# Weights in host-made contiguous blocks, one block of small constants, and more zero matmuls at the start, in a hybrid decoder layer on eight cores

### Which function is being tuned?

```python
h = rms_norm(x, g_pre_mix)
proj = h @ w_in                      # 1024 x 3072
rq, rk, rv, rg, aq, ak, av = jnp.split(proj, split_idx, axis=-1)
ret = retention_branch(rq, rk, rv, rg, positions)      # 8 heads, decaying state, GroupNorm, * silu(rg)
att = dilated_attention_branch(aq, ak, av, positions)  # 8 heads x 64, windows (128,1), (512,4), (2048,16)
mix = jnp.concatenate([ret, att], axis=-1) @ w_out
x = x + rms_norm(mix, g_post_mix)
h = rms_norm(x, g_pre_ffn)
f = (silu(h @ w_gate) * (h @ w_up)) @ w_down
x = x + rms_norm(f, g_post_ffn)
```

### What does the change do?

The host lays every weight out in blocks, one for each load, in the order in which the load writes them: partition by partition, one unbroken stretch for each partition. Gate and up columns of a unit stand in one block, so that a half of a feed-forward panel is one load in place of two. The gains, positions, frequencies, key decay and identity, formerly five loads on five semaphores, are one block of 128 x 296 words, loaded first on ScalarE's queue and awaited once. The zero matmuls ahead of the first product become nine, and one more follows each of the first three tiles of the first q chunk. The scratch buffers keep their order, with the big ones begun at a fixed address.

```diff
+FIRSTS = (2 * KT, CHUNKS, FREQS, HIST * RET_HEADS, P)
...
     def panel_src(p, half):
...
         if p < P_OUT:
-            col, n = {P_Q: (AQ, W), P_K: (AK, W), ...}[p]
-            return [(0, n, D["w_in"][rows, col:col + n])]
-        if p < P_FFN:
-            return [(0, 512, D["w_out"][rows, (p - P_OUT) * 512:(p - P_OUT + 1) * 512])]
-        u = slice((p - P_FFN) * FW, (p - P_FFN + 1) * FW)
-        return [(0, FW, D["w_gate"][rows, u]), (FW, FW, D["w_up"][rows, u])]
+            return D[PANEL_NAMES[p]][half]
+        return D["out_halves"][2 * (p - P_OUT) + half] if p < P_FFN else D["ffn_halves"][2 * (p - P_FFN) + half]
...
-                for at, cols, src in panel_src(n // 2, n % 2):
-                    sp.dma_start(raw_of(n)[:, :, at:at + cols], src.rearrange("(k p) n -> p k n", p=P)).then_inc(raw_signal(n)[0], 16)
+                sp.dma_start(raw_of(n)[:, :, 0:width(n // 2)], panel_src(n // 2, n % 2)).then_inc(raw_signal(n)[0], 16)
...
                 sp.dma_start(raw_of(2 * p + k // 4)[:, k % 4:k % 4 + PIECE[p], :],
-                             D["w_in"][k * P:(k + PIECE[p]) * P, col:col + W].rearrange("(k p) n -> p k n", p=P)).then_inc(tiles_loaded[p][at], 16)
+                             D[PANEL_NAMES[p]][at]).then_inc(tiles_loaded[p][at], 16)
...
-            sp.dma_start(ident[:], D["ident"]).then_inc(S["consts"], 16)
             load_xT(2)
-            sp.dma_start(k_decay[:], D["k_decay"]).then_inc(S["decay_in"], 16)
...
-                sp.dma_start(down_raw[:, j % 2], D["w_down"][j * FW:(j + 1) * FW, :].rearrange("(f p) n -> p f n", p=P)).then_inc(down_loaded[j % 2], 16)
+                sp.dma_start(down_raw[:, j % 2], D["down"][j]).then_inc(down_loaded[j % 2], 16)
...
                     last = products(ps[:, bank, :], ..., [k], k == 0, k == KT - 1)
+                    if (i, p) == (0, P_Q) and k < 3:
+                        zeros(1)
...
-            for _ in range(6):
-                nc.tensor.matmul(ps[:, 5, 0:OWN], qz[:, 0, 0, 0:P], qz[:, 0, 0, :], start=True, stop=True)
+            def zeros(n):
+                for _ in range(n):
+                    nc.tensor.matmul(ps[:, 5, 0:OWN], qz[:, 0, 0, 0:P], qz[:, 0, 0, :], start=True, stop=True)
+
+            zeros(9)
...
-            act.dma_start(gain_cols[:], D["gain_cols"]).then_inc(S["gain_in"], 16)
-            act.dma_start(pos[:], D["positions"]).then_inc(S["tables"], 16)
-            act.dma_start(freq[:], D["freq"].broadcast_to([P, FREQS])).then_inc(S["tables"], 16)
+            act.dma_start(firsts[:], D["firsts"]).then_inc(S["firsts_in"], 16)
             first_high(0, 0)
-            act.wait_ge(S["gain_in"], 16)
+            act.wait_ge(S["firsts_in"], 16)
...
+    def tiles(w, k):
+        return w.reshape(w.shape[0] // (k * P), k, P, w.shape[1]).transpose(0, 2, 1, 3)
+
+    laid = {PANEL_NAMES[p]: tiles(w_in[:, at:at + n], k) for p, (at, n, k) in cols.items()}
+    laid["out_halves"] = np.concatenate([tiles(w_out[:, n:n + 512], 4) for n in (0, 512)])
+    both = [np.concatenate([w[:, u * FW:(u + 1) * FW] for w in (w_gate, w_up)], 1) for u in range(UNITS)]
+    laid["ffn_halves"] = np.concatenate([tiles(w, 4) for w in both])
+    laid["down"] = tiles(w_down, 2)
```

More of the change, by code:

```diff
@@ L51 @@
 FAR_CHUNKS = NEAR0 // P
+FIRSTS = (2 * KT, CHUNKS, FREQS, HIST * RET_HEADS, P)
 P_Q, P_K, P_V, P_R, P_RQK, P_RV, P_GATE, P_OUT, P_FFN = 0, 1, 2, 3, 4, 5, 6, 7, 9
 PANELS = P_FFN + UNITS
+PANEL_NAMES = {P_Q: "q_tiles", P_K: "k_tiles", P_V: "v_tiles", P_R: "r_halves", P_RQK: "rqk_halves", P_RV: "rv_halves", P_GATE: "gate_halves"}
 def turns_parts():
@@ L94, in build_program @@
     begin = lambda name: place[name][0]
-    ident, ssq, rstd, minus_half, quarter, gain_cols, stat, raw, ring0, ring1 = row(
-        (nc.sbuf_base + 31) // 32 * 32, ("ident", [P], F32), ("ssq", [CHUNKS], F32), ("rstd", [CHUNKS], F32), ("minus_half", [CHUNKS], F32),
-        ("quarter", [1], F32), ("gain_cols", [2, KT], F32), ("stat", [12, 16], F32), ("raw", [2, KT // 2, 512], F32),
+    firsts, ssq, rstd, minus_half, quarter, stat, raw, ring0, ring1 = row(
+        (nc.sbuf_base + 31) // 32 * 32, ("firsts", [sum(FIRSTS)], F32), ("ssq", [CHUNKS], F32), ("rstd", [CHUNKS], F32), ("minus_half", [CHUNKS], F32),
+        ("quarter", [1], F32), ("stat", [12, 16], F32), ("raw", [2, KT // 2, 512], F32),
@@ L100, in build_program @@
         ("ring0", [2, KT, 512], F32R), ("ring1", [2, KT, 512], F32R))
-    (ret_w, hT_own, cosT, sinT, freq, pos, posf, k_decay, qz, head_cols, q_decay, far_mask, pair_mask, near_out, kT, v_near, xin, xT, hrow, hT, krow,
-     small, k_out, kd_split, probT) = row(
+    (ret_w, hT_own, cosT, sinT, posf, qz, head_cols, q_decay, far_mask, pair_mask) = row(
         after("ring1"), ("ret_w", [2, KT, RQK], F32R), ("hT_own", [2, KT, OWN], F32R), ("cosT", [CHUNKS, 2 * FREQS], F32),
[L105 to L108, removed]
+        ("sinT", [CHUNKS, 2 * FREQS], F32), ("posf", [CHUNKS], F32), ("qz", [HEADS // 2, 2, OWN], F32),
+        ("head_cols", [4 * RET_DV], F32), ("q_decay", [OWN_CHUNKS, RET_HEADS], F32), ("far_mask", [FAR], F32), ("pair_mask", [2], F32))
@@ L109, in build_program @@
+    same_line = begin("cosT") + 16896
+    near_out, kT, v_near, xin, xT, hrow, hT, krow, small, k_out, kd_split, probT = row(
+        same_line, ("near_out", [OWN_CHUNKS, W], F32), ("kT", [HEADS // 2, NEAR], F32), ("v_near", [NEAR_CHUNKS, W], F32),
         ("xin", [2, DM], F32), ("xT", [2, KT, P], F32), ("hrow", [2, DM], F32R), ("hT", [2, 2, KT, P], F32R), ("krow", [W], F32), ("small", [3, RQK], F32),
         ("k_out", [HEADS // 2, P], F32), ("kd_split", [2, RQK], F32R), ("probT", [2, NEAR_CHUNKS, P], F32))
+    starts = [sum(FIRSTS[:n]) for n in range(len(FIRSTS) + 1)]
@@ L111, in build_program @@
+    gain_cols, pos, freq, k_decay, ident = (firsts[:, b:e] for b, e in zip(starts, starts[1:]))
+    gain_cols = gain_cols.rearrange("p (g k) -> p g k", k=KT)
+    pos = pos.bitcast(I32)
+    k_decay = k_decay.rearrange("p (c h) -> p c h", h=RET_HEADS)
     qrow = sb("qrow", [P, OWN_CHUNKS, W], F32, begin("hrow"))
@@ L154, in build_program @@
     PIECE = {P_Q: 1, P_K: 2, P_V: 2}
-    sem_names = """consts post_in gain_in warm half_hi half_lo tables decay_in pool_step angles_done tables_done dve_step act_step
+    sem_names = """firsts_in post_in warm half_hi half_lo pool_step angles_done tables_done dve_step act_step
         x_sum x_mean x_root hT_hi hT_lo
@@ L210, in panel_src @@
     def panel_src(p, half):
-        rows = slice(half * DM // 2, (half + 1) * DM // 2)
         if p < P_OUT:
-            col, n = {P_Q: (AQ, W), P_K: (AK, W), P_V: (AV, W), P_R: (RK, RQK), P_RQK: (RQ, 2 * RQK), P_RV: (RV, W), P_GATE: (RG, W)}[p]
-            return [(0, n, D["w_in"][rows, col:col + n])]
-        if p < P_FFN:
-            return [(0, 512, D["w_out"][rows, (p - P_OUT) * 512:(p - P_OUT + 1) * 512])]
-        u = slice((p - P_FFN) * FW, (p - P_FFN + 1) * FW)
-        return [(0, FW, D["w_gate"][rows, u]), (FW, FW, D["w_up"][rows, u])]
+            return D[PANEL_NAMES[p]][half]
+        return D["out_halves"][2 * (p - P_OUT) + half] if p < P_FFN else D["ffn_halves"][2 * (p - P_FFN) + half]
     def raw_of(n):
@@ L223, in raw_signal @@
     def raw_signal(n):
-        dmas = lambda m: len(panel_src(m // 2, m % 2))
         if n // 2 in raw_elsewhere:
-            return raw_loaded[n // 2][n % 2], 16 * dmas(n)
-        return raw_loaded[None][n % 2], 16 * sum(dmas(m) for m in range(n % 2, n + 1, 2) if m // 2 not in raw_elsewhere and m // 2 not in PIECE)
+            return raw_loaded[n // 2][n % 2], 16
+        return raw_loaded[None][n % 2], 16 * sum(m // 2 not in raw_elsewhere and m // 2 not in PIECE for m in range(n % 2, n + 1, 2))
     def tile_done(p, k):
@@ L308, in load_tiles @@
                 k = at * PIECE[p]
-                col = {P_Q: AQ, P_K: AK, P_V: AV}[p]
                 sp.dma_start(raw_of(2 * p + k // 4)[:, k % 4:k % 4 + PIECE[p], :],
-                             D["w_in"][k * P:(k + PIECE[p]) * P, col:col + W].rearrange("(k p) n -> p k n", p=P)).then_inc(tiles_loaded[p][at], 16)
+                             D[PANEL_NAMES[p]][at]).then_inc(tiles_loaded[p][at], 16)
             load_first_xT(0, 0)
@@ L447, in turn_four @@
                 for t in range(4):
-                    last = nc.tensor.transpose(ps[:, bank, t * P:(t + 1) * P], src[:, t * P:(t + 1) * P], ident[:])
+                    last = nc.tensor.transpose(ps[:, bank, t * P:(t + 1) * P], src[:, t * P:(t + 1) * P], ident)
                 last.then_inc(S[signal], 1)
@@ L522, in near @@
                     pe.wait_ge(S["oT_done"], n)
-                    nc.tensor.transpose(ps[:, X + 1, 0:P], near_oT[:], ident[:]).then_inc(S["near_back"], 1)
+                    nc.tensor.transpose(ps[:, X + 1, 0:P], near_oT[:], ident).then_inc(S["near_back"], 1)
                 if kind == 3 and n < PAIRS:
@@ L526, in near @@
                     for j in range(4):
```

(49 more changed lines are left out.)

### What does the profiler show before the change?

How to read it: one execution, slowest core, us unless ns; L and a number is a source line. 1 busy time by engine, 2 the same in 40 slices (tenths; PEclk the granted TensorE clock), 3 DMA queues, 4 the chain that set the end, 5 groups by cost and what they waited for, 6 DMA issues and landing times.

```text
span 624.1 us, 8365 instructions; the slowest of 8 cores (617.7 to 624.1 us)
## 1 busy us (share of the span) xinstructions
PE 603.0 (97%) x3284; PEld 491.1 (79%) x3284; DVE 316.6 (51%) x617; ACT 278.6 (45%) x443; POOL 29.3 (5%) x35
## 2 busy tenths in 40 slices
PE   6999999999999999999999999799999999999995
PEld 4888888788778778778888887688888888888884
DVE  4884333332442443343357764857865555555424
ACT  4776333443434343344246342247844455555322
POOL 0000000000000000000000004410000000000000
PEclk7999999999999999999999997899999999999999
DMA  7971131012131221211465938469566665555201
GB/s 184 334 235 67 67 119 67 35 59 95 52 101 51 77 77 53 100 51 56 122 212 196 258 86 244 159 190 313 196 212 203 200 200 184 181 165 185 100 0 67
DMA packets 53381, 86.61 MB, mean 139 GB/s; under 512 B 5600, under 2 KB 34528, under 8 KB 53088
## 3 DMA queue, kind: packets, MB, share of 16 engines
q1 hardware_dynamic: 52912, 86.07, 43.3%
q10 hardware_dynamic: 432, 0.03, 0.0%
HBM read 79.25 MB, written 6.83 MB: 138 GB/s over the span
## 4 chain that ended last, share of the span: by engine, by line
PE 90%; DMA 5%; DVE 2%; issue 1%; ACT 1%; SPq 1%; POOLq 0%; POOL 0%; DVEq 0%
PE ps L441 74%; PE ps L481 6%; DMA raw<-in_w_in 4%; PE ps L448 2%; PE ps L518 2%; PE ps L502 1%; DMA v_far<-v_rows 1%; PE ps L776 1%; PE ps L507 1%; PE ps L542 1%; PE ps L527 1%; ACT ring L820 1%; PE ps L699 1%; PE ps L536 0%; DVE stat L1438 0%
## 5 line engine op out<-in xcount | busy, mean ns | idle before, releaser
L441 PE MATMUL ps<-ring,hT 128*128 128x512 f32 x672 | 167.8, 400 | 0.0
L441 PEld LDWEIGHTS ps<-ring,hT 128*128 128x128 f32 x672 | 122.5, 188 | 35.4 <-issue 8.8
L441 PE MATMUL ps<-ring,h2T 128*128 128x512 f32 x528 | 124.7, 392 | 0.3 <-DVE h2T L1515 0.3
L441 PEld LDWEIGHTS ps<-ring,h2T 128*128 128x128 f32 x528 | 98.2, 188 | 20.5 <-DVE h2T L1515 0.5
L441 PE MATMUL ps<-ring,hT_own 128*128 128x512 f32 x288 | 75.6, 423 | 4.7 <-DVE ring L1266 4.7
L820 ACT ACTIVATE ring<-raw,gain_cols 128x512 fp32r<-128x512 f32 x104 | 66.8, 714 | 17.1 <-DMA raw<-in_w_in 17.1
L441 PEld LDWEIGHTS ps<-ring,hT_own 128*128 128x128 f32 x288 | 57.9, 205 | 19.1 <-issue 3.9
L1193 DVE SCALAR_TENSOR_TENSOR ring<-raw,gain_cols,ring 128x512 fp32r<-128x512 f32 x96 | 65.5, 745 | 2.4 <-ACT ring L820 2.3
L441 PE MATMUL ps<-down_w,aT 128*128 128x512 f32 x264 | 62.1, 390 | 0.0
L441 PEld LDWEIGHTS ps<-down_w,aT 128*128 128x128 f32 x264 | 49.4, 188 | 10.7 <-DVE aT L1551 0.5
L1137 ACT ACTIVATE silu<-ps,rstd 128x256 f32<-128x256 f32 x22 | 10.4, 474 | 85.2 <-PE ps L441 82.1
(11 more groups left out here) (198 smaller groups left out, 648.4 us busy)
## 6 DMA issues: line engine op xcount, KB each, us to landing
down_raw<-in_w_down SPq DMA_DIRECT2D x11, 1024.0 KB, 8.9
raw<-in_w_gate SPq DMA_DIRECT2D x20, 512.0 KB, 5.1
raw<-in_w_up SPq DMA_DIRECT2D x20, 512.0 KB, 6.9
xin<-in_x SPq DMA_DIRECT2D x16, 512.0 KB, 3.9
xT<-in_xT SPq DMA_DIRECT2D x14, 512.0 KB, 3.4
raw<-in_w_in SPq DMA_DIRECT2D x4, 1024.0 KB, 9.5
raw<-in_w_out SPq DMA_DIRECT2D x4, 1024.0 KB, 6.9
v_rows<-v_out SPq DMA_DIRECT2D x10, 256.0 KB, 2.1
```

Source lines behind the costliest of these rows:

```text
L441: last = nc.tensor.matmul(dst, stationary(s, k), moving(m, k), start=start and k == ks[0] and n == 0, stop=stop and k == ks[-1] and n == 2)
```

### How fast was the old version?

| what | before |
|---|---|
| device time, median of 3 (lowest to highest) | 628.73 us (627.77 to 629.29) |
| the profiled execution's own time | 626.12 us |
| its span, slowest core (core 7); core 1; core 5 | 624.1 us; 617.7 us; 623.7 us |
| TensorE (PE) busy, share of the span, core 7 | 603.0 us, 97% |
| VectorE (DVE), ScalarE (ACT), GpSimd (POOL) busy | 51%, 45%, 5% |
| granted clock, 0 to 20 us: core 7; core 5; core 1 | 0.74; 0.91; 1.00 |
| granted clock, 20 to 100 us, all cores | 1.00 |
| zero matmuls (L570), core 7; core 1 | 1.19 to 5.48 us; 1.19 to 6.68 us, 12 records each |
| DMA, core 7, 8 to 12 us; 14 to 16 us | 131 GB/s, share 0.86; 366 GB/s, share 1.02 |
| packets of the execution | 53381, 86.61 MB; 34528 under 2 KB |

### What was expected?

TensorE, 97% busy, was taken to bound the kernel. With up to 4.3 us won on core 7 and about 3 on core 5, the slowest core's win was taken as 4 us: 624.7 us, range 620.5 to 628.3.

### What happened to the run time?

New time over old: 0.9932, so faster.

The kernel after takes 624.85 us (median of 13 executions, 623.28 to 628.26) against 629.02 us before: ratio 0.9932, 95% interval 0.9913 to 0.9951, or 4.2 us less. The profiled execution took 628.26 us; its slowest core, core 1, has a span of 626.2 us, the others 616.6 to 622.1 us. It is the longest of the 13, so it is read by its stretches and not by its span. On the means the change is worth 4.3 us (629.36 to 625.06).

What follows compares the result with a forecast made beforehand.

Steps and rivals of the forecast that it cites:

- The feed-forward part gains nothing: Feed-forward part: 72 matmuls follow at 227 ns without waiting on a load, so larger packets and saved issues buy nothing.
- The start, "up to 4.3 us" on core 7: Start on core 7: 2.3 us from matmuls at full clock and 2.0 us from an earlier start, up to 4.3 us.
- the term for core 5: Start on core 5: it loses only about 1 us there; with the gate panel's load it wins about 3 us.
- The forecast for the slowest core: Core 5 at 623.7 us against core 7's 624.1: the slowest core wins 3 to 4.5 us, taken as 4.
- The gate panel's load, "may take most of that wait away": Retention, core 5: loading the gate panel from one block may remove most of PE's 2.5 us wait for rv.
- The way to the slower side: Start: constants delay tiles by 0.8 us, zero matmuls end after the tiles; 630.5 us; slower by over 0.2%: 0.07.

### Why the time was right and half of its reasons were not

The forecast was 624.7 us, from a win at the start and a win at one load in the middle; measured were 624.85 us. That the two agree is luck: a large term that the forecast did not have came in where two of its terms were too large.

**The main cause, which the forecast missed: the addresses of the buffers in SBUF.** The merged constants moved the weight rings by 608 bytes, and the fixed address at which the change begins its big buffers moved hT, the activations of the history, by 1056. With only these addresses changed (and three small constants placed ahead of the rings for it) the kernel took 625.58 us on the mean against 628.76 (ratio 0.9949, interval 0.9931 to 0.9967). All the rest of the change, with every large buffer at its old address, took 626.85 us against 628.50 (ratio 0.9974, interval 0.9949 to 0.9999). So the addresses are worth 3.2 us and the rest 1.6, though the intervals (2.1 to 4.3 and 0.1 to 3.2 us) overlap. On the trace the effect is one of pace, at a clock of 1.00 and without a new wait: the 512-column matmuls of ring and hT follow one another at 227 ns in place of 233, and the history part takes 268.4 us in place of 269.9 on every core (268.5 with only the addresses moved). It was there in all kernels with the new addresses and in none with the old, whatever their loads and zero matmuls. That accounts for 1.4 of the 3.2 us. The time is that of the slowest of eight cores; the mean span of the eight fell by 2.0 us with the addresses alone (622.4 to 620.4) and by 1.4 with all the rest (622.0 to 620.6). Most of what is left of the 3.2 us is that the slowest core stood less far above that mean with the addresses alone (by 3.2 us in place of 4.3), and the traces show no stretch for it. Nor was it shown what in the chip makes the pace. The row that could have raised the question stood in the profile before: 400 ns for a matmul in the history, 392 in the feed-forward part, of the same shape.

**The feed-forward part gains nothing: right.** Its 72 matmuls took 16.36 us before and 16.35 to 16.38 after, and it lasted 186.9 us in both, although its loads of gate and up columns became half as many and its packets larger.

**The start, "up to 4.3 us" on core 7: the right place, the wrong mechanism and too large.** The step summed a clock held at full rate (2.3 us) and an earlier first stretch (2.0 us). The clock did stay at 1.00 on all cores. But with the zero matmuls alone it did so too, and the start, up to the second turn of keys, ended at 48.8 us on the mean against 49.0: PE at full clock waits longer for the same tiles. In the kernel before, too, the late starts went with slow loads and not with the clock by itself: from 8 to 14 us core 7 had a clock of 0.50 and loads at 180 GB/s, while core 2, at 0.72 and 307 GB/s, ended its start at 47.2 us, as early as core 1 at 1.00. With everything in, the start ended at 48.0 us, 2.6 us earlier on core 7 (50.9 to 48.3) and 1.0 us on the mean of eight cores. None of the parts that were run alone gave that: 48.8 us with the zero matmuls, 48.7 with the blocks, 49.2 with the addresses. Every kernel with the merged constants ended its start at 47.6 to 48.3 us on the mean, also with the old rows of the weights (48.1), the old addresses (47.6) or the old zero matmuls (48.3, on the six cores whose clock was 1.00 from 20 us on). So the one block of constants, in place of five small loads on four semaphores, is the likeliest source; no run had it alone, so this is not shown. The starts of the cores scatter by 2 to 4 us within one execution. The same scatter spoiled the term for core 5, forecast at about 1 us and measured at 1.8 (48.6 to 46.7): one profile's cores were taken for fixed properties of the cores. The forecast for the slowest core also left out core 0, which stood at 623.5 us.

**The gate panel's load, "may take most of that wait away": wrong.** Its two halves took 10.9 us from issue to landing on the mean of eight cores before and 10.9 after, and PE's longest wait for rv behind it grew from 2.5 us (core 5) to 3.6 (core 1, the slowest after). The length of the rows did not set its time. What did was not tested; between 340 and 355 us on core 5 before, the core's DMA engines were busy 0.90 of the time, at 238 GB/s, with this load, those of far values and a 1 MB table at once:

```profile
340.00:355.00 15.00, 15.00 (x176) 12.70 (x175) 9.80 (x19) 2.67 (x5) 0.00 (x0) 1.00 0.90 238
```

The last three numbers are the granted clock, the DMA share and GB/s; after, on core 1 from 339 to 356 us, they are 1.00, 0.81 and 234. The Trainium skill (DMA: Bandwidth & Descriptors, Specifications) puts the smallest transfer for line rate at 512 B. The trace agrees here: the rows of this panel were 2 KB before and 8 KB after, and the load took the same 10.9 us.

**The way to the slower side, a block of constants that delays the tiles: half seen.** This step had the block delay the tiles by 0.8 us and the time become 630.5 us. On core 7 ScalarE took up its first activations at 5.59 us in place of 3.89, and the first product began at 8.51 us in place of 8.14. The next three tiles came without further waits, and the start ended 1.0 us earlier on the mean, so nothing was lost.

### What carries over to other kernels?

Where two stretches of the same matmul differ in pace without a wait and at the same clock, suspect the addresses of its operands, and test it by moving buffers and nothing else. A change that merges small constants or fixes a buffer's start also moves the large buffers behind it; hold their addresses fixed before crediting the loads. Keeping the clock up saves only work that is ready to run (here 0.2 us of the start, 49.0 to 48.8): look first whether the engine waits for data in that stretch.

### What did the runs show that was not expected?

- The pace of a float32r matmul of 512 columns depends on where its two operands lie. The distance from ring to hT was 168448 bytes (329 x 512) at 227 ns, 64 bytes less at 229 ns, 32 bytes more or less at 233 ns, and 168000 (328 x 512 + 64) at 233 ns before. In the kernel before, ring and h2T are 135168 bytes apart (264 x 512), ring and hT_own 81920 (160 x 512), and both pairs ran at 227 ns with all starts at 32 bytes past a multiple of 64. This fits a rule of distances in multiples of 512, but no mechanism was shown.
- The matmuls of 256 columns of ret_w and hT went the other way: 114 ns each before, 120 ns after, 117 to 118 ns with 32 or 64 bytes of shift. So the best placement for one pair was not that for the other, and the history part was shortest, 268.2 us, with hT 64 bytes earlier than in the change.
- The Trainium skill (SBUF — State Buffer, Operand start alignment) lets an fp32 operand start at any multiple of 4 bytes, as a rule of legality and not of speed. All layouts here keep it; the pace still went from 227 to 233 ns.
- The Trainium skill (TensorE: Matmul & The Clock Gate, Step-by-step: what each phase is for) says that loading the next tile's weights does not steal SBUF read bandwidth from the running matmul. Here the rings' matmuls slowed from 227 to 233 ns when only hT, which supplies the stationary side, and the history's other working buffers moved by 32 bytes. Whether it was that read or another engine's access to the moved buffers is open.
